# Hybrid encoder, two layers: a new order in the convolution stage, an earlier weight split, unrolled layers and a rebuilt final norm

### Which function is being tuned?

```python
for l in range(2):                                    # x is 1024 tokens x 1024, float32
    h = rmsnorm(x, norm_g[l]); proj = h @ w_in[l]     # 8,464 columns, split into branches a, b, c and gates
    o_a = windowed_gqa(...)                           # 8 heads of 64, window of 128
    o_b = diff_attention(...)                         # 4 heads, difference of two softmaxes
    qkv = silu(conv5(c_qkv))                          # per channel, 5 taps, centred
    o_c = gated_delta(forwards) + gated_delta(backwards)   # chunks of 64, q and k scaled to unit length
    y_* = (o_* * silu(z_*)) @ w_bo_*[l]
    merged = sigmoid(gates) weighted sum of y_a, y_b, y_c
    x = x + merged @ w_out[l]
return rmsnorm(x, final_g)
```

### Which lines change?

- `load_x`: for odd tiles VectorE instead of ScalarE copies the second half of a turned tile.
- Windowed stage: GpSimd splits one more weight block (`UNITS + 2`), and the full attention stage no longer begins with `split(1)`.
- `prepare`, first head: the input loads no longer wait for the cleared buffers, of which only the edges are cleared; the loads, the mask, the tanh, the evictions and `unit_length(0)` have a new order.
- Merge: the far half (chunks 4 to 7) of the first two blocks of `w_out` is loaded by itself after step 5 and split ahead of step 7 instead of step 12; the last layer loads `final_g` as a row on all partitions instead of the next layer's first weights.
- The loop over layers is a Python loop, so the program holds both layers.
- Final norm: the sum of squares becomes one column per tile; tiles are turned while the root is computed, scaled at eviction from PSUM by VectorE (near half, and the far half of tiles 2 and 5) or by ScalarE and GpSimd (other far halves), and stored from eight buffers.

```diff
@@ signals
-        AHEAD["diff"] = SIDE_AHEAD_IN
+        AHEAD["diff"] = SIDE_AHEAD
@@ final_norm
-                rstd = sb("fin_rstd", [P, S])
-                fin_o = [sb(f"fin_o{s}", [P, D]) for s in range(2)]
+                rstd = sb("fin_rstd", [P, NT])
+                fin_o = [sb(f"fin_o{t}", [P, D]) for t in range(NT)]
+                both = (2, 5)
+                totals = pairs[3][:, 0, 0:NT]
 # sync
-                        if t:
-                            sp.wait_ge(q["stored"], START + 16 * t)
-                        sp.dma_start(out[0, t * P:(t + 1) * P, :], fin_o[t % 2][:]).then_inc(q["stored"], 16)
+                        sp.wait_ge(q["near"], START + t + 1)
+                        sp.wait_ge(q["far"], START + far_done(t))
+                        sp.dma_start(out[0, t * P:(t + 1) * P, :], fin_o[t][:]).then_inc(q["stored"], 16)
 # tensor
-                    total_squares(pe).then_inc(q["total"], 1)
                     for t in range(NT):
-                        pe.wait_ge(q["scaled"], START + KC)
...
+                        last = nc.tensor.matmul(totals[:, t:t + 1], x_sq[:, t * P:(t + 1) * P], ones[:, 0:1],
+                                                start=True, stop=True)
+                    last.then_inc(q["total"], 1)
+                    for t in range(NT):
+                        if t == 3:
+                            pe.wait_ge(q["log"], START + 1)
+                        if t >= 4:
+                            pe.wait_ge(q["near"], START + t - 3)
+                            pe.wait_ge(q["far_scaled"], START + far_done(t - 4))
+                        for k in range(KC):
+                            last = nc.tensor.transpose(pairs[t % 4][:, k // 4, k % 4 * P:(k % 4 + 1) * P],
+                                                       xT[:, k, t * P:(t + 1) * P], ident)
+                        last.then_inc(q["turned"], 1)
 # scalar, tiles other than 2 and 5
-                        nc.scalar.activation(fin_o[t % 2][:, HALF:D], bank(2 + n % 4), ACT.Copy).then_inc(q["copied1"], 1)
+                        nc.scalar.activation(fin_o[t][:, far], pairs[t % 4][:, 1, :], ACT.Copy, scale=rstd[:, t:t + 1])\
+                            .then_inc(q["far_scaled"], 1)
 # gpsimd, the same tiles
+                        nc.gpsimd.tensor_tensor(fin_o[t][:, far], fin_o[t][:, far], g_row[:, far], ALU.mult)\
+                            .then_inc(q["far"], 1)
 # vector
-                    for k in range(KC):
-                        nc.vector.scalar_tensor_tensor(out=xT[:, k, :], in0=xT[:, k, :], scalar=g[:, k:k + 1], in1=rstd[:],
-                                                       op0=ALU.mult, op1=ALU.mult).then_inc(q["scaled"], 1)
...
-                        nc.vector.tensor_copy(fin_o[t % 2][:, 0:HALF], bank(2 + n % 4)).then_inc(q["copied0"], 1)
+                        for half, part in enumerate((near, far) if t in both else (near,)):
+                            last = nc.vector.scalar_tensor_tensor(out=fin_o[t][:, part], in0=pairs[t % 4][:, half, :],
+                                                                  scalar=rstd[:, t:t + 1], in1=g_row[:, part],
+                                                                  op0=ALU.mult, op1=ALU.mult)
+                        last.then_inc(q["near"], 1)
@@ windowed stage, gpsimd
-                    for k in range(7, UNITS + 1):
+                    for k in range(7, UNITS + 2):
                         split(k)
@@ full attention stage, gpsimd
-                    split(1)
@@ prepare, sync
-                    sp.wait_ge(q["pad"], START + 3)
...
-                    for n in order:
-                        load(0, n)
+                    load(0, 1)
+                    load(0, 0)
+                    weights(2)
+                    load(0, 2)
                     for d in range(2):
                         load_decay(0, d)
-                    for k in range(2, 4):
-                        weights(k)
+                    weights(3)
@@ prepare, gpsimd, head 0
-                        mask(h, 0)
-                        low(4 * h + 2)
-                        if h == 0:
+                            mask(h, 0)
+                            low(4 * h + 2)
+                        else:
+                            low(2)
                             low(3)
                             set_signals("delta")
+                            mask(0, 0)
@@ prepare, scalar, head 0
                             out_half(0, 0)
+                            tanh(1, 0)
                             out_half(0, 1)
-                            tanh(1, 0)
+                            tanh(0, 0)
                             out_half(0, 2)
-                            tanh(0, 0)
-                            out_half(0, 3)
                             square(1, 0)
                             square(0, 0)
+                            out_half(0, 3)
                             to_exp(0, 0)
...
                         to_tokens("v", v_tok[:, h, :], 0.5, h)
+                        if h == 0:
+                            out_half(0, 7)
...
-                        out_half(h, 7)
+                        if h:
+                            out_half(h, 7)
@@ prepare, vector
-                        nc.vector.memset(X[n][:], 0.0).then_inc(q["pad"], 1)
+                        for edge in (slice(0, 2), slice(S + 2, S + 4)):
+                            nc.vector.memset(X[n][:, edge], 0.0).then_inc(q["pad"], 1)
...
                         unit_length(1)
+                        unit_length(0)
                         silu(2)
-                        unit_length(0)
@@ merge, sync
+                    def far(s):
...
+                        sp.dma_start(w_stage[s][:, 4:KC, :], w_l[:, 4:KC, s * P:(s + 1) * P]).then_inc(q[f"far_in{s}"], 16)
...
+                        if i == FAR - 2:
+                            for s in range(2):
+                                far(s)
...
-                    load_first(sp, q, ds((DEPTH - 1) - l, 1), lambda s: sp.wait_ge(q[f"w_lo{s}"], START + LAST))
+                    if l < DEPTH - 1:
+                        load_first(sp, q, slice(l + 1, l + 2), lambda s: sp.wait_ge(q[f"w_lo{s}"], START + LAST))
+                    else:
+                        sp.wait_ge(q["w_lo0"], START + LAST)
+                        sp.dma_start(g_row, final_g.partition_broadcast(P)).then_inc(signal["fin"]["g_in"], 16)
@@ merge, gpsimd
-                            pool.wait_ge(q[f"w_in{s}"], START + 16 * i)
-                            if i == OUT:
+                            if i == FAR:                       # FAR = 7, OUT = 12
                                 far_stage, far_hi, far_lo = (w[s][:, 4:KC, :] for w in (w_stage, w_hi, w_lo))
+                                pool.wait_ge(q[f"far_in{s}"], START + 16)
...
+                            pool.wait_ge(q[f"w_in{s}"], START + 16 * i)
@@ build_program
-        layers = nc.Fori(0, DEPTH)
-        with layers as l:
+        for l in range(DEPTH):
```

More of the change, by code:

```diff
@@ L129, in build_program @@
         SIGNALS["load"] = (["const", "eps"] + [f"x_in{t}" for t in range(NT)] + ["turned", "copied0", "copied1",
-            "summed", "spread", "next_set"])
+            "copied2", "summed", "spread", "next_set"])
         AHEAD["fin"] = {}
-        SIGNALS["fin"] = ["g_in", "total", "log", "root", "scaled", "turned", "copied0", "copied1", "stored"]
+        SIGNALS["fin"] = ["g_in", "total", "log", "root", "turned", "far_scaled", "near", "far", "stored"]
         AHEAD["proj"] = {}
@@ L164, in build_program @@
             "squared", "total", "log", "root", "tanh", "z_gate", "normed", "gated", "x_in0", "x_in1",
-            "x_squared", "x_sq", "next_set", "far_hi"]
+            "x_squared", "x_sq", "next_set", "far_in0", "far_in1", "far_hi"]
         PLACE = {"load": 0, "proj": 1, "win": 0, "diff": 1, "prep": 0, "delta": 1, "merge": 0, "fin": 2}
@@ L293, in build_program @@
         g_next = small[:, 32:32 + KC]
+        g_row = w_stage[0][:].rearrange("p k e -> p (k e)")
         def load_first(sp, q, layer, free):
@@ L335, in _ @@
                             if n >= BANKS:
-                                pe.wait_ge(q[f"copied{half}"], START + t - BANKS // 2 + 1)
+                                of = t - BANKS // 2
+                                if half == 0:
+                                    pe.wait_ge(q["copied0"], START + of + 1)
+                                else:
+                                    pe.wait_ge(q[f"copied{1 + of % 2}"], START + of // 2 + 1)
                             for k in range(4):
@@ L354, in _ @@
                         nc.scalar.activation(sq[:], xin[t][:], ACT.Square, accum_out=total[:, t:t + 1]).then_inc(q["summed"], 1)
-                        into, of = copied(act, t, 1)
-                        nc.scalar.activation(into, of, ACT.Copy).then_inc(q["copied1"], 1)
+                        if t % 2 == 0:
+                            into, of = copied(act, t, 1)
```

(58 more changed lines are left out.)

### What does the profiler show before the change?

How to read it: one execution, slowest core, us unless ns; L and a number is a source line. 1 busy time by engine, 2 the same in 40 slices (tenths; PEclk the granted TensorE clock), 3 DMA queues, 4 the chain that set the end, 5 groups by cost and what they waited for, 6 DMA issues and landing times. The chain is left out here.

```text
span 2945.6 us, 39988 instructions
## 1 busy us (share of the span) xinstructions
PE 2738.3 (93%) x15338; PEld 2207.9 (75%) x15338; DVE 1540.7 (52%) x1903; ACT 1144.4 (39%) x1900; POOL 1221.3 (41%) x1122
## 2 busy tenths in 40 slices
PE   8989999999879999999899999899998899999995
PEld 5868777777768779777667778777776777897874
DVE  4147536776456443475241665377754764235733
ACT  3124424666345414431121343266654453244111
POOL 1464325443245450256325633444332554305650
PEclk9999999999989999999999999999999999999997
DMA  5252223231344556753234332423213564567432
GB/s 195 93 143 94 84 83 116 88 99 65 129 147 161 186 159 161 247 165 122 87 132 121 117 100 72 124 87 99 81 58 122 179 196 151 164 186 240 137 108 84
DMA packets 398039, 381.56 MB, mean 130 GB/s; under 512 B 92177, under 2 KB 336529, under 8 KB 397841
## 3 DMA queue, kind: packets, MB, share of 16 engines
q1 hardware_dynamic: 358864, 296.92, 33.6%
q10 hardware_dynamic: 38976, 82.00, 7.5%
HBM read 248.75 MB, written 130.09 MB: 129 GB/s over the span
## 5 line engine op out<-in xcount | busy, mean ns | idle before, releaser
L266 PE MATMUL pair<-h_hi,w_hi 128*128 128x512 f32 x1792 | 744.2, 415 | 110.1 <-ACT ev L281 56.1
L266 PE MATMUL pair<-h_hi,w_lo 128*128 128x512 f32 x1792 | 713.4, 398 | 0.0
L266 PE MATMUL pair<-h_lo,w_hi 128*128 128x512 f32 x1792 | 713.0, 398 | 0.0
L246 POOL TENSOR_TENSOR w_hi<-w_stage,masks 128x256 fp32r<-128x256 f32 x312 | 257.3, 856 | 681.9 <-PE pair L266 613.0
L266 PEld LDWEIGHTS pair<-h_hi,w_hi 128*128 128x128 f32 x1792 | 345.4, 193 | 237.3 <-issue 87.3
L266 PEld LDWEIGHTS pair<-h_hi,w_lo 128*128 128x128 f32 x1792 | 344.5, 192 | 76.5
L266 PEld LDWEIGHTS pair<-h_lo,w_hi 128*128 128x128 f32 x1792 | 345.9, 193 | 71.4 <-issue 5.3
L281 ACT ACTIVATE ev<-pair 128x512 f32<-128x512 f32 x224 | 132.6, 592 | 400.8 <-PE pair L266 399.8
L251 POOL TENSOR_TENSOR w_lo<-w_stage,w_hi 128x256 fp32r<-128x256 f32 x312 | 247.8, 826 | 6.1
L1447 ACT ACTIVATE diff_p<-pair,diff_stat 128x1024 f32<-128x1024 f32 x128 | 143.1, 1118 | 127.4 <-DVE diff_stat L1550 123.4
L1693 POOL TENSOR_TENSOR w_lo<-w_stage,w_hi 128x256 fp32r<-128x256 f32 x128 | 138.1, 1110 | 109.2 <-ACT w_hi L1805 109.2
(11 more groups left out here) (297 smaller groups left out, 5123.6 us busy)
## 6 DMA issues: line engine op xcount, KB each, us to landing
w_stage<-in_w_in SPq DMA_DIRECT2D x134, 512.0 KB, 4.2
proj<-ev ACTq DMA_DIRECT2D x132, 512.0 KB, 2.7
gate<-proj SPq DMA_DIRECT2D x48, 512.0 KB, 3.7
prep_x<-proj SPq DMA_DIRECT2D x24, 512.0 KB, 5.3
resid<-xT SPq DMA_DIRECT2D x16, 512.0 KB, 6.3
diff_vx<-proj SPq DMA_DIRECT2D x16, 512.0 KB, 3.3
prep_g<-gc_rows SPq DMA_DIRECT2D x16, 512.0 KB, 5.6
qd_t<-prep_eg SPq DMA_DIRECT2D x16, 512.0 KB, 2.6
```

Of the source, the lines that this page charges most:

```text
L246: last = nc.gpsimd.tensor_tensor(w_hi[s][:, part], w_stage[s][:, part], bcast(ones, PIECE), ALU.mult)
L266: last = nc.tensor.matmul(bank(self.banks[half]), a[s][:, c, :], b[:, c, w], start=(c == 0 and n == 0), stop=(c == KC - 1 and n == 2))
```

### How long did it take before?

| | |
|---|---|
| median of 3 runs | 2941.32 us (2940.42 to 2941.53) |
| the profiled execution's own time | 2948.06 us |
| its span in the profile | 2945.6 us |
| granted TensorE clock, mean | 0.971 |
| PE busy | 2738.3 us (93%) |
| DVE / ACT / POOL busy | 1540.7 / 1144.4 / 1221.3 us |

### What was predicted before the run?

With TensorE busy for 93% of the span, only its waits and the end could give time. The terms summed to 51 us, taken as 49 because some waits would return behind others, predicting 2892 us, range 2878 to 2906.

### Did it help?

The kernel now needs 3.0% less time.

| | before | after |
|---|---|---|
| median of 4 runs | 2941.43 us (2940.42 to 2945.13) | 2854.69 us (2851.58 to 2857.16) |
| profiled execution, its own time | 2948.06 us | 2851.58 us |
| span in the profile | 2945.6 us | 2849.7 us |
| granted TensorE clock, mean | 0.971 | 0.984 |
| PE busy | 2738.3 us | 2707.7 us |

The kernel became faster by 86.7 us: ratio 0.970, 95% interval 0.9686 to 0.9714.

A forecast was written before the change was run, and what follows sets the result against it.

The forecast's parts named there:

- What bounds the kernel: Whole kernel: TensorE is busy for 93% of the span, so only its waits and the end can give time.
- The first head: First head of prepare: TensorE waits 7.0 and 5.7 us; 9 of these 12.7 us come back per layer, 18 us.
- The wait of 5.7 us: First head of prepare: TensorE waits 5.7 us for a split whose weights landed late behind the inputs.
- Loads that start 3.3 us earlier: Start of prepare: earlier loads, with weights ahead of the third input and reordered evictions, give back 9 us per layer.
- Final norm: End of the kernel: 41.8 us after the last x_sq shrink to near 20 us, 22 us less.
- Merge: Merge: far splits moved to step 7 turn TensorE's 4.1 us wait into perhaps 1 us; 3 us a layer, 6 us.
- Loop's turn: Between the layers: 4.7 us from last x_sq to the next stage's first work; unrolling saves 4 us, once.
- Loading x: Loading x at the kernel's start gives 1 us.
- The windowed stage's extra split: Windowed stage: delays its end by about 2 us but starts the next stage's sines earlier; taken as 0.
- The way to the other side: Stage entries: doubled program makes instruction waits 8 us instead of 4 in fourteen stages, costing 56 us, 2948 us; slower overall: 0.03.

### Why was the prediction wrong, and where it was right?

The measured cause of the gain is the order of work on the three helper engines in the first head of the convolution stage. With the whole stage of before put back alone, the changed kernel took 2907.26 us instead of 2854.69, so 52.6 of the 86.7 us are its. Three moves make it up; their costs put back alone add up to 53.7 us by the medians and to 61.5 by the lengths of the stage in the traces, where the whole stage costs 53.6. For the first two below the kernel of before, run beside them, was some 3 us slower than beside the changed kernel; compared through it they cost 19.6 and 17.0 us. So each carries a large part, but the shares are rough:

- ScalarE runs tanh and squares ahead of evictions that wait for TensorE, and VectorE scales the query earlier. Both put back, the rest kept: 2876.88 us, 22.2 slower.
- GpSimd makes the low parts of two weight blocks ahead of a mask that waits for a late exponential. Put back alone: 2874.94 us, 20.2 slower.
- ScalarE evicts the last projection half ahead of the next head's tanh and squares. Put back alone: 2866.03 us, 11.3 slower.

Point by point:

- **What bounds the kernel: right.** TensorE was busy for 93% of the span; the time came from its waits and from the end.
- **The first head, forecast at 18 us: the step that failed,** in size and in cause. It counted two waits, 12.7 us together, expected 9 of them back in each layer, and added nothing for the clock. What came back is 27.3 and 27.5 us. In the trace of before that head has five waits of 18.6 us together, and after the change 1.6 us are left: nearly all went. The forecast also left out the clock. Behind three of these waits the granted clock fell to half; its mean was 0.87 over the first 88.3 us of the stage before, and 0.98 over the 71.7 us that took the same place after. While TensorE worked at half clock it lost some 7 us more (an estimate: half of the working time in the three low stretches, 3.2, 4.8 and 5.5 us). Waits and clock of this head give 17.0 + 6.8 = 24 of the 27.3 us, and two waits of 0.9 us in later heads went too. With the last eviction late and TensorE kept busy by 32 matmuls that nobody needs, no stretch at half clock appeared, so the half clock follows from the wait.
- **The wait of 5.7 us, put down to weights that landed late behind the inputs: wrong cause.** They did land late in the kernel of before, but their high part was ready at 802.4 us and GpSimd began the low part at 812.8, behind the mask. GpSimd's own idle time, 24.7 us, ended with the mask's exponential. With only the load order put back the kernel took 2854.11 us, and with only the mask put first 2874.94.
- **Loads that start 3.3 us earlier, as part of the gain: wrong.** With the buffers cleared whole and waited for, the kernel took 2855.24 us; with the load order put back, 2854.11 us. Both are the changed kernel's time, so with the new orders the head has that slack. Earlier loads under the old orders were not run.
- **Final norm, forecast 22 us: 21.0, in part by luck.** It went from 41.8 to 20.8 us. The 64 transposes took 9.25 us instead of the forecast 11.6, since the forecast's 0.18 us each came from 40 of which most ran at half clock. Behind the last of them 8.3 us followed instead of 5.8 (the forecast's 0.6, 1.6, 2.6 and 1 us for two engines, a store and the tail): the transfers of the eight stores now follow each other almost without a gap from about 2837 to 2848 us. The two errors cancel.
- **Merge, forecast 6 us: 9.2 by the traces,** 4.5 and 4.7 in the two layers. The waits for the splits fell from 4.7 to 1.2 us in layer 0 and from 4.1 to 0 in layer 1, while a wait for VectorE grew by 1 us in each. About 5 us of matmuls at half clock behind the wait of 4.1 us went in each layer too, half of which was lost time, and in layer 1 some 3.5 us at half clock came elsewhere: the clock again was not in the sum.
- **Loop's turn, forecast 4 us: 4.0.** TensorE's wait there fell from 9.1 to 5.1 us, and VectorE's from 4.7 to 0.6.
- **Loading x, forecast 1 us: 1.0.** The windowed stage's extra split, forecast at 0: the projection and attention stretch is 2.4 and 1.7 us shorter.
- **The way to the other side, longer entries into every stage: did not happen as told.** TensorE's waits at the entries grew from 46.4 to 50.5 us in all. The entry into the full attention stage grew from 4.0 to 6.2 us in each layer, behind the stage with the extra split; the entry into the convolution stage costs 4.0 us before and after. No run separates the longer program from the split.

The terms outside the convolution stage are read from the two traces; none of these changes was put back alone. The terms of the forecast add up to 51 us, taken as 49. Against these 51 the traces' 95.9 us are 37 more in prepare, 3 more in the merge, 6 more in stretches taken as unchanged, and 1 less in the final norm. The traces' 95.9 us is 9 more than the medians' 86.7; the profiled executions lie that far from their medians, and in which stretches those 9 us lie is open.

The Trainium skill, page "TensorE: Matmul & The Clock Gate", section "What's actually happening", says that "the default state is throttled, and activity releases the throttle". This case's rows agree: 0.43 us from matmul to matmul behind the wait, 0.23 us a little later, and no such stretch where filler matmuls kept TensorE busy. The Trainium skill, on the same page, section "HAM oscillation — how this bites in real kernels", warns that a wait for data can send each piece of work into a cold start; here the waits were for other engines, and three of five in one head had a low stretch behind them.

### What carries over to other kernels?

Where several engines feed one busy engine, read each helper's own queue at every wait: the instruction in front of the needed one, and what that waits for, may be the cause, while the inputs of the needed one were there long before. Put work that waits long (an eviction that waits for TensorE, a mask that waits for an exponential) behind work that TensorE will need next. Count every wait of the stretch, not only the two largest, and add what the work behind each wait loses at half clock, read from the spacing of the matmuls in the trace.

### What was not expected of the hardware?

A wait of TensorE costs more than its length: the 7.03 us wait at the end of the first head was followed by 5.3 us of matmuls 0.43 us apart, which at 0.23 us apart would have taken 2.8. A wait of 4.9 us was followed by seven matmuls at half clock. The length of a wait alone does not tell: in the changed kernel a wait of 1.9 us in the merge of layer 1 was followed by some 3.5 us at half clock, and the same wait in layer 0 by none. The final norm's transposes of 128 columns took about 0.20 us each at half clock and 0.11 at full clock. That their mean fell from 0.18 us for the 40 of before to 0.145 us for 64 in a row (9.25 us) is mostly the clock: 5 of the 9.25 us ran at full clock, against 2.3 of the 7.26.
